# First and last chunk of a hybrid decoder layer: load order, products of constants at the start, projections block by block, squares in the order of writing

## The diff under test

```diff
+def halves(kind, c):
+    return (1, 0) if kind in ("mix", "fin") and c == 1 else (0, 1)
@@ first_loads (GpSimd)
+            pool.wait_ge(S["xin00"], at("xin00", 0))
             load(("w13", 0, 0, 0), w13_d[0][0], ("up", 0, 0, 1, 1, 3), i=0)
+            pool.wait_ge(S["slot0"], at("slot0", "w13", 0, 0, 0))
+            load(("w13", 0, 0, 1), w13_d[0][1], ("up", 0, 0, 3, 1, 3), i=1)
             pool.dma_start(out=walpha[0:16, :], in_=walpha_d).then_inc(S["walpha"], tick16("walpha"))
             pool.dma_start(out=walpha[16:17, :], in_=balpha_d).then_inc(S["walpha"], tick16("walpha"))
-            pool.wait_ge(S["xin00"], at("xin00", 0))
-            pool.wait_ge(S["xin01"], at("xin01", 0))
-            load(("w13", 0, 0, 1), w13_d[0][1], ("up", 0, 0, 3, 1, 3), i=1)
             pool.wait_ge(S["xin10"], at("xin10", 1))
             pool.wait_ge(S["xin11"], at("xin11", 1))
@@ store (SyncE)
+            if (t, c) == (NT - 1, 1):
+                for lo in range(0, 8, 2):
+                    sp.wait_ge(S["h"], at("h", "fin", t, c, lo + 1))
+                    sp.dma_start(out=out_d[t * 2 + c, :, lo:lo + 2, :], in_=xT[:, lo:lo + 2, sl(c)]).then_inc(
+                        S[f"out{c}"], tick16(f"out{c}", t))
+                return
@@ group (TensorE)
-        def group(key, b, reader, items):
+        def group(key, b, reader, items, late={}):
...
             for i, (o, a, r, first, last) in enumerate(items):
+                if i in late:
+                    pe.wait_ge(S[late[i][0]], late[i][1])
                 ins = pe.matmul(o, a, r, start=first, stop=last)
@@ ones (TensorE)
-                pe.wait_ge(S["sq"], at("sq", kind, t, c, 1))
+                pe.wait_ge(S["sq"], at("sq", kind, t, c, 0))
             b = ring()
+            blocks = list(range(n)) if n < 8 or halves(kind, c)[0] == 0 else [4, 5, 6, 7, 0, 1, 2, 3]
             group(("ones", kind, t, c), b, ("ln", kind, t, c),
-                  [(banks[b][:, 0:w], onesD[:], sq[:, kc, 0:w], kc == 0, kc == n - 1) for kc in range(n)])
+                  [(banks[b][:, 0:w], onesD[:], sq[:, kc, 0:w], i == 0, i == n - 1) for i, kc in enumerate(blocks)],
+                  late={4: ("sq", at("sq", kind, t, c, 1))} if n == 8 else {})
@@ ffn (TensorE)
-                            pe.wait_ge(S["h"], at("h", kind, t, s, 7))
-                            proj(("up", t, l, j, s, 1), ("silu", t, l, j, s), wv, jj, 8, hT, s)
+                            first = j == 0 and s == 0
+                            if not first:
+                                pe.wait_ge(S["h"], at("h", kind, t, s, 7))
+                            proj(("up", t, l, j, s, 1), ("silu", t, l, j, s), wv, jj, 8, hT, s,
+                                 {kc: ("h", at("h", kind, t, s, kc)) for kc in range(8)} if first else {})
@@ pe_prog, start
         pe.wait_ge(S["setup"], at("setup"))
+        for i in range(72):
+            pe.matmul(banks[7][:, 0:128], onesD[:], onesV[:], start=True, stop=True)
         ones("f1", 0, 0)
@@ squares (ScalarE)
-            for hf in range(2):
+            for n, hf in enumerate(halves(kind, c)):
...
                 act.activation(out=sq[:, hf * 4:hf * 4 + 4, 0:w], in_=src[:, hf * 4:hf * 4 + 4, :], func=AF.Square).then_inc(
-                    S["sq"], tick("sq", kind, t, c, hf))
+                    S["sq"], tick("sq", kind, t, c, n))
@@ act_prog, start
         act.wait_ge(S["const"], 16)
+        act.activation(out=lnv[:, 0:1], in_=small[:, 0:1], func=AF.Square)
         squares("f1", 0, 0)
```

More of the change, by code:

```diff
@@ L479, in ones, with proj @@
             else:
-                pe.wait_ge(S["sq"], at("sq", kind, t, c, 1))
+                pe.wait_ge(S["sq"], at("sq", kind, t, c, 0))
             b = ring()
+            blocks = list(range(n)) if n < 8 or halves(kind, c)[0] == 0 else [4, 5, 6, 7, 0, 1, 2, 3]
             group(("ones", kind, t, c), b, ("ln", kind, t, c),
-                  [(banks[b][:, 0:w], onesD[:], sq[:, kc, 0:w], kc == 0, kc == n - 1) for kc in range(n)])
-        def proj(key, reader, wv, m, kch, src, s):
+                  [(banks[b][:, 0:w], onesD[:], sq[:, kc, 0:w], i == 0, i == n - 1) for i, kc in enumerate(blocks)],
+                  late={4: ("sq", at("sq", kind, t, c, 1))} if n == 8 else {})
+        def proj(key, reader, wv, m, kch, src, s, late={}):
             b = ring()
             group(key, b, reader, [(banks[b], wv[:, kc, m * 128:(m + 1) * 128], src[:, kc, sl(s)], kc == 0, kc == kch - 1)
-                                   for kc in range(kch)])
+                                   for kc in range(kch)], late=late)
         def ffn(t, l):
```

## What the kernel has to compute

```
x = x + 1/2 * SwiGLU_1(RMSNorm(x))             # width 2816
x = x + Mixer(RMSNorm(x))                      # gated linear attention and pooling, merged by gates
x = x + CrossAttention(RMSNorm(x), RMSNorm(mem))   # 4 heads, 256 memory tokens
x = x + 1/2 * SwiGLU_2(RMSNorm(x))
out = RMSNorm(x)

rmsnorm(x, g) = x * rsqrt(mean(x * x) + 1e-6) * g
swiglu(h, w1, w3, w2) = (silu(h @ w1) * (h @ w3)) @ w2
```

## Baseline

| | us |
|---|---|
| median of 3 runs (lowest, highest) | 3215.33 (3213.43, 3216.0) |
| profiled execution | 3217.5 |
| its span on the slowest core, core 2 | 3216.0 |
| spans of the other cores | 3208.6 to 3215.2 |
| mean granted TensorE clock, eight cores | 0.995 to 0.997 |
| TensorE (PE) busy | 3118.9 (97%) |
| VectorE (DVE) busy | 1301.1 (40%) |
| ScalarE (ACT) busy | 928.3 (29%) |
| GpSimd (POOL) busy | 185.1 (6%) |

### One profiled run, no edit

How to read it: one execution, slowest core, us unless ns; L and a number is a source line. 1 busy time by engine, 2 the same in 40 slices (tenths; PEclk the granted TensorE clock), 3 DMA queues, 4 the chain that set the end, 5 groups by cost and what they waited for, 6 DMA issues and landing times.

```text
span 3216.0 us, 42636 instructions; the slowest of 8 cores (3208.6 to 3216.0 us)
## 1 busy us (share of the span) xinstructions
PE 3118.9 (97%) x15321; PEld 1466.1 (46%) x15628; DVE 1301.1 (40%) x1935; ACT 928.3 (29%) x1375; POOL 185.1 (6%) x300
## 2 busy tenths in 40 slices
PE   6999999999999999999999999999999999999997
PEld 2544454444444454444444445444444444544443
DVE  2222467622421357641332236763242124676212
ACT  3211452412211155231221135342122114524111
POOL 0000001000000000100000000010000000001000
PEclk9999999999999999999999999999999999999998
DMA  8675343344754443344384453244357353423443
GB/s 171 117 160 106 64 80 113 74 79 73 124 100 72 86 87 66 118 79 71 55 171 71 76 98 68 51 144 79 61 99 137 63 97 64 88 66 79 73 69 88
DMA packets 51192, 292.40 MB, mean 91 GB/s; under 512 B 5536, under 2 KB 5680, under 8 KB 25776
## 3 DMA queue, kind: packets, MB, share of 16 engines
q0 software_dynamic: 38944, 249.33, 43.1%
q1 hardware_dynamic: 12048, 40.30, 3.5%
HBM read 495.94 MB, written 22.02 MB: 161 GB/s over the span
## 4 chain that ended last, share of the span: by engine, by line
PE 90%; DVE 4%; issue 2%; DMA 2%; ACT 2%; DVEq 0%; ACTq 0%; SPq 0%; POOLq 0%
PE psum_all L453 89%; DVE sb_hT L1041 1%; PE psum_all L464 1%; ACT ov_sq L788 1%; DVE sb_hT L1038 1%; DMA sb_slot<-xa_wo 1%; DMA ov_xin<-x 0%; DMA sb_slot<-xa_wv 0%; DMA sb_slot<-xa_wk 0%; DVE sb_xT L1296 0%; DVE sb_xT L1326 0%; ACT ov_rstd L804 0%; ACT ov_lnv L796 0%; DVE ov_ga_hi L1287 0%; ACT L796 0%
## 5 line engine op out<-in xcount | busy, mean ns | idle before, releaser
L453 PE MATMUL psum_all<-sb_hT,sb_slot 128*128 128x512 bf16 x7821 | 1738.2, 380 | 25.0 <-DVE sb_hT L1041 8.6
L453 PEld LDWEIGHTS psum_all<-sb_hT,sb_slot 128*128 128x128 bf16 x8000 | 777.9, 98 | 944.4 <-issue 29.8
L453 PE MATMUL psum_all<-ov_gated,sb_slot 128*128 128x512 bf16 x2760 | 608.4, 379 | 2.9
L1055 DVE TENSOR_TENSOR ov_gated<-psum_all,ov_sl 128x512 bf16<-128x512 f32 x352 | 242.3, 691 | 901.1 <-PE psum_all L453 884.4
L819 ACT ACTIVATE ov_sl<-psum_all 128x512 bf16<-128x512 f32 x352 | 209.7, 597 | 922.2 <-PE psum_all L453 901.0
L453 PEld LDWEIGHTS psum_all<-ov_gated,sb_slot 128*128 128x128 bf16 x2816 | 275.5, 98 | 332.3
L788 ACT ACTIVATE ov_sq<-sb_xT 128x2048 bf16<-128x2048 f32 x64 | 121.3, 1907 | 735.3 <-DVE sb_xT L1085 429.9
L453 PE MATMUL psum_all<-sb_slot,sb_hT 128*128 128x512 bf16 x992 | 233.3, 379 | 1.7
L297 POOL DMA_DIRECT2D sb_slot<-ffn_w x176 | 93.4, 531 | 1837.3 <-PE psum_all L453 1801.8
L453 PEld LDWEIGHTS psum_all<-sb_slot,sb_hT 128*128 128x128 bf16 x1024 | 95.9, 98 | 105.5 <-issue 4.5
L1085 DVE SCALAR_TENSOR_TENSOR sb_xT<-psum_all,ov_xin 128x512 f32<-128x512 f32 x64 | 44.2, 691 | 220.2 <-PE psum_all L453 220.2
(11 more groups left out here) (140 smaller groups left out, 2007.0 us busy)
## 6 DMA issues: line engine op xcount, KB each, us to landing
sb_slot<-ffn_w POOLq DMA_DIRECT2D x88, 1024.0 KB, 9.7
sb_slot<-ffn_w POOLq DMA_DIRECT2D x88, 704.0 KB, 7.3
sb_slot<-w_in POOLq DMA_DIRECT2D x44, 1024.0 KB, 10.1
out<-sb_xT SPq DMA_DIRECT2D x16, 1024.0 KB, 19.2
ov_xin<-x SPq DMA_DIRECT2D x14, 1024.0 KB, 18.1
sb_slot<-w_up_a POOLq DMA_DIRECT2D x8, 1024.0 KB, 8.0
sb_slot<-w_mix_out POOLq DMA_DIRECT2D x8, 1024.0 KB, 8.1
sb_slot<-kq_s POOLq DMA_DIRECT2D x8, 1024.0 KB, 7.0
```

What stands on the lines that cost most here:

```text
L453: ins = pe.matmul(o, a, r, start=first, stop=last)
L1055: dve.tensor_tensor(out=gated[:, j, sl(s)], in0=banks[BANK.get(key, 0)], in1=sl_t[n % 2][:], op=ALU.mult).then_inc(S["gated"], tick("gated ...
```

## Forecast, written ahead of the run

TensorE, busy 97% of the 3216.0 us span, was taken to bound the kernel. Gains of 9.4 (start), 7.3 (mixer), 2.6 (cross-attention) and 5.8 (end) sum to 25.1, giving 3190.2 us; range 3184 to 3199.

## Timing with the edit

Change in run time: -0.65%.

The changed kernel took 3202.35 us (median of 22), the kernel before 3215.24 beside it; the ratio is 0.9935, with a 95% interval from 0.992 to 0.995. In the 13 executions of 24 in which all eight cores stood at full clock the slowest core took 3189.8 us (3188.2 to 3192.5), against 3214.7 before; the mean core took 3185.3 against 3210.3. So the change is worth 25 us at full clock, and 21 by the ratio above. The profile after is read on cores 4 to 7, which took 3184.2, 3186.8, 3182.5 and 3185.0 us; in the profile before the same cores took 3215.2, 3209.2, 3210.1 and 3210.6.

The account below looks back on a forecast made before the run.

Parts of the forecast that it names:

- Start, 9.4: First loads to xa_wk's second half: x ahead of the weights brings TensorE there at 75.3 instead of 84.71, gaining 9.4 us.
- the bound of 26: Start: a first projection behind 26 us, forecast at 20.6, would show the prediction wrong.
- first weights late: Rival at the start: slot 0 lands at 26, slot 1 at 38; gain 3 to 6 us, 3194 to 3197; chance 0.15.
- the same bytes must still arrive: Start: DMA engines are full in both kernels, so not all of the 11.8 us earlier second sub-chunk is kept.
- forecast 2.4 us wait: Start: TensorE, there at 72.9, waits about 2.4 us for xa_wk's second half, landing at 75.3.
- more than that: Rival: xa_wk load in time (2.4 more) and the 4.4 us wait for xa_wo shrinks by as much; 3183; chance 0.12.
- Block waits and 72 products: Start: block-wise waits for h save nothing, and the 72 products buy no clock for the first projections.
- Mixer, 7.3: Four mixer starts: squaring the written half first leaves one square after block 0, gaining 1.8 to 1.86 us each, 7.3 us.
- Cross-attention, 2.6: Four cross-attention starts: four of the mean's eight products fill the 0.65 us wait for second squares, gaining 2.6 us.
- The same edit of order at fin: Final norm, tiles 0 to 2: squaring the written half first hides nothing on the path, 0 us.
- End, 5.8: Kernel end: square 1.87, four products ahead 1.7, other four at full clock 0.85, stores 1.3; sum 5.8 us.
- Slower rival: Rival: TensorE's clock stays low at the start; each 512-column product costs 0.21 us more, 250 give 3219; chance 0.04.

Follow-up runs that it names:

- e1: Kernel before with only the square order changed (mixer and final norm of sub-chunk 1: blocks 4-7 first): 3198.5 us mean core, 11.8 less than before; ratio 0.9966.
- e6: Changed kernel with the means of eight products unsplit, waiting for both halves of the squares: 3190.6 us mean core, 5.3 slower; ratio to before 0.993.
- e3: Kernel before with the new order of first loads alone: 3203.8 us mean core, 6.5 less than before; ratio 1.0007.
- e8: Changed kernel with chunk 1's second half and memT held back until slot 0 has landed: 3188.6 us mean core, 3.4 slower; ratio to before 0.9926.
- e10: e5 plus 110 products of constants between the first mean and the first projection: 3184.1 us mean core, 1.2 less than the changed kernel; ratio to before 0.991.
- e4: Changed kernel without the 72 products and ACT's dummy, whole h awaited again: 3185.0 us mean core, against 3185.3 for the changed kernel; ratio to before 0.9926.
- e2: Changed kernel with the old order of first loads: 3188.0 us mean core, 2.7 slower than the changed kernel; ratio to before 0.9944.
- e7: Changed kernel with the last sub-chunk stored in two pieces, not four: 3188.3 us mean core, before at 3211.2 in this batch; ratio 0.9951.
- e9: Changed kernel with the memory's loads and products one half pair later: 3192.5 us mean core, 6.3 slower than the changed kernel; ratio to before 0.9979.
- e11: e10 and e9 together: 3192.3 us mean core, with before at 3211.2; ratio 0.9975.
- e12: e11 with 20 products of constants inside the last mean: 3192.2 us mean core against 3192.3, not resolved.
- e5: Changed kernel with slot 1 issued when chunk 0 is in, not when slot 0 has landed: 3185.1 us mean core, 0.2 less, not resolved; ratio to before 0.9914.

## Review

### Why the prediction was right, and where its steps were not

The forecast, 3190.2, lies 0.4 us from the 3189.8 of executions at full clock; the median of all of them, 3202.35, lies beyond its range. The sum of 25.1 was met while several terms were not: that a start which took another path, a term put at nothing (1.3 and 0.9) and an end that gave less came to the same sum is in part luck.

- **Start, 9.4: total near, path missed.** The 9.4 measured is the mean of four cores from 5.1 to 13.8, of one profiled execution each. By the mean cores it is less: 25.0 less e1's 11.8, e6's 5.3 and the 1.0 of the stores leaves 6.9, an estimate that takes the edits as independent; e3 alone gave 6.5. I let x blocks 0-3 land at 7.6 and slot 0 be issued at 7.7. They landed near 10 and all of chunk 0 at 14.0 (10.8 forecast), because x did not move at 0.33 MB/us from its first byte; the queue moved 0.12, 0.16 and 0.24 MB in us 5, 6 and 7. The packets of slot 0 came 3.7 us after its issue (4.2 assumed), and the load took 15.1 us instead of 12.8. The first projection came at 25.9 to 26.9 instead of 20.6, about the bound of 26 that I had named as a sign of being wrong, and where the rival "first weights late" put it; the second sub-chunk started at 43.9 to 46.1 instead of 40.1. On the packets, the DMA: Bandwidth & Descriptors page of the Trainium skill (Latency and other measured facts) has a first byte about 1 us after issue for a load that GpSimd issues; this trace has 3.7 us while x fills the engines.
- **Why the late weights cost nothing.** The rival also had slot 1 at 38 and the xa_wk load at 79 to 81. Slot 1 landed at 35.5, 9.1 us after its issue, since by then memT was nearly through. The step "the same bytes must still arrive" held: the second half of xa_wk was forecast to land at 75.3 and landed at 76.1. TensorE, forecast to wait there from 72.9 on (72.3 without the old wait of 0.62, which the sum kept), arrived only at 76 to 78. Its own lateness took the place of the forecast 2.4 us wait. e8 and e10 show both bounds: earlier weights end in a wait elsewhere.
- **Part of the start gain came later.** Of the 9.4 measured, 7.4 stood at the xa_wk point. The other 2.0 came behind it: 1.0 as a shorter wait for xa_wo in the mean (on core 5 it was 0.2 longer), 0.6 as the slow products that followed this wait on core 4 before, the rest as shorter waits for xa_wv and xa_wq. I had that effect in the rival "more than that" only.
- **Block waits and 72 products: nothing,** as worked out; e4 shows it. That the same edits are worth about 4 us with the old load order I had not said (an estimate: e2 is 22.3 us below before, of which 18.1 are those of e1, e6 and the stores).
- **Mixer, 7.3.** Right in mechanism: TensorE waited 0.2 us per tile, nothing else became late, and the waits gave 7.2. But 1.3 came on top, as slow products that no longer follow the wait; I had written that behind waits of 1.6 and 1.9 us no product was slow, which holds in the first tile only.
- **Cross-attention, 2.6: mis-sized, 3.3.** Per tile 0.82: 0.65 us of wait, and 0.17 by which the products behind it start sooner. The same edit of order at fin, costed at 0, gave 0.29 in each of three tiles.
- **End, 5.8: 5.1.** The square, 1.9, held. The stores gave 1.0, not 1.3 (e7). The other four products of the mean were forecast at the upper level; they took 1.02 to 1.79, 1.4 in the mean of the four cores, so 0.4 of the 0.85 was lost. From last block written to last scaled 10.6 us, with 10.4 forecast.
- **Slower rival.** TensorE was at full clock from the second sub-chunk on in the cores compared here. Its price was also mis-added: 250 extra slow products of 0.21 us give 3190.2 + 52.5, about 3243, and not 3219.

### What to carry to other kernels

Where a queue of first loads is full from end to end, reordering moves the wait from one consumer to the next; work out when the last of the queued loads lands and when the engine would be there on its own, and expect the later of the two. Edits that attack the same idle stretch substitute for each other, so measure each alone and each taken out of the whole: the load order was 6.5 us alone and 2.7 on top. A reduction over two halves should take the half that is complete first; alone it gave 11.8 of the 25 us, at the price of an index. A wait of 2 us can cost nearly twice its length, as products at the lower clock follow it on some executions; count it on every core and in every tile, and not only in the first.

### What the runs showed of the hardware

**A pair of cores can hold a lower clock from the start to about 200 us.** In 25 of 118 executions of kernels with the new load order, and in 1 of 94 with the old one, one or two pairs of neighbouring cores had a mean clock of 0.985 to 0.988 while the others had full clock, and took some 25 us more. Four traces have such cores (e3, e7, e9, e11) and agree; e7's core 5 (engines' busy us; then the granted clock, DMA share, GB/s):
```profile
0.00:50.00 50.00, 30.41 (x164) 0.80 0.96 200
50.00:100.00 50.00, 50.00 (x228) 0.81 0.68 111
...
150.00:200.00 50.00, 50.00 (x214) 0.81 0.75 143
200.00:250.00 50.00, 48.30 (x223) 0.99 0.80 149
```
Core 6 of the same execution, one pair further:
```profile
50.00:100.00 50.00, 49.89 (x284) 1.00 0.81 135
```
The granted clock is 0.81, between the two levels, until 200 to 205 us, and 1.00 from there on, TensorE being busy nearly without a pause before and after. All the loss is in that stretch: 157 us at 0.81 is 30 us of work (an estimate), less the waits it hides. Among e7, e9, e11 and e12 it fell on 20 of 49 executions, beside 1 of 35 of the kernel before. Whether the earlier start of dense work brings it about stays open: e5, e6, e8 and e10, run on another chip, had none in 27 executions with x loaded ahead of the weights as well, and e1, which has the old load order, shows 0.81 from 50 to 200 us on cores 4 and 5 of its trace. It is one reason why the measured ratio (0.9935) says less than what full-clock cores gain.

**Clock after a pause.** Eight products of 512 columns behind a pause of 4.9 to 5.1 us ran at the lower level on all eight cores before (3.57 us). Behind 3.1 to 3.3 us they took 1.89 on four cores of e1 and e6 and up to 3.57 on the other eight. Behind 2.14 us four products took 1.02 to 1.79 in the changed kernel. Behind the 1.9 to 2.0 us at the mixer, six of 32 waits before were followed by products at the lower level. The same pause thus does not give the same clock on every core.
